# Even layer: another order of weight slabs, and seven mixed tiles rounded into the recurrence's buffers

**Profile.** One profiled execution on the slowest core, in us unless ns is written; L12 is line 12 of the kernel. 1 busy time (PEld: TensorE's weight loads), 2 busy tenths in 40 slices (PEclk: granted clock), 3 DMA queues, 4 the chain that ended last, 5 costly groups with the idle time before them and its releaser, 6 DMA issues.

```text
span 2214.2 us, 29462 instructions
## 1 busy us (share of the span) xinstructions
PE 2056.8 (93%) x12698; PEld 1665.6 (75%) x12698; DVE 1157.4 (52%) x1547; ACT 804.8 (36%) x1086; POOL 89.9 (4%) x61
## 2 busy tenths in 40 slices
PE   6998789999999999878799999999999979799886
PEld 5786587888888887648688888887777768588665
DVE  7355645543444535555454334467666642553853
ACT  3245523322223324552332222244545442333232
POOL 4010110000000001012000000000000000200000
PEclk9999999999999999988999999999999989899988
DMA  5220001222322322001022232233222222132010
GB/s 200 105 79 1 31 12 57 95 83 98 114 90 79 110 104 74 6 1 41 21 95 95 85 115 95 73 122 120 76 96 76 95 76 84 41 114 77 1 39 38
DMA packets 25472, 166.81 MB, mean 75 GB/s; under 512 B 2816, under 2 KB 3072, under 8 KB 9472
## 3 DMA queue, kind: packets, MB, share of 16 engines
q1 hardware_dynamic: 25344, 164.93, 21.5%
HBM read 162.82 MB, written 2.10 MB: 74 GB/s over the span
## 4 chain that ended last, share of the span: by engine, by line
PE 79%; DVE 11%; ACT 7%; issue 3%; DMA 0%; POOL 0%; DVEq 0%; SPq 0%; ACTq 0%; POOLq 0%
PE bank L582 22%; PE bank L584 22%; PE bank L583 21%; PE bank L608 4%; PE bank L822 3%; DVE ring_low L1696 2%; PE bank L729 2%; ACT ring_high L1235 1%; PE bank L716 1%; DVE arena L2174 1%; ACT arena L1498 1%; PE bank L1156 1%; PE bank L836 1%; PE bank L791 1%; ACT arena L1353 0%
## 5 line engine op out<-in xcount | busy, mean ns | idle before, releaser
L582 PE MATMUL bank<-arena_split,ring_high 128*128 128x512 f32 x2252 | 892.8, 396 | 57.8 <-DVE ring_low L1696 40.8
L583 PE MATMUL bank<-arena_split,ring_high 128*128 128x512 f32 x2252 | 882.2, 392 | 0.0
L584 PE MATMUL bank<-arena_split,ring_low 128*128 128x512 f32 x2252 | 881.8, 392 | 0.0
L582 PEld LDWEIGHTS bank<-arena_split,ring_high 128*128 128x128 f32 x2252 | 426.4, 189 | 161.9 <-DVE ring_low L1696 35.2
L583 PEld LDWEIGHTS bank<-arena_split,ring_high 128*128 128x128 f32 x2252 | 426.5, 189 | 92.2 <-issue 4.3
L584 PEld LDWEIGHTS bank<-arena_split,ring_low 128*128 128x128 f32 x2252 | 426.1, 189 | 89.6
L1696 DVE TENSOR_TENSOR ring_low<-ring,ring_high 128x2048 fp32r<-128x2048 f32 (+3 forms) x161 | 344.3, 2140 | 160.3 <-ACT ring_high L1235 159.5
L1235 ACT ACTIVATE ring_high<-ring 128x2048 fp32r<-128x2048 f32 (+3 forms) x161 | 284.3, 1768 | 385.6 <-PE bank L584 383.1
L1253 ACT ACTIVATE arena<-bank 128x512 f32<-128x512 f32 x72 | 43.1, 599 | 259.6 <-DVE bank L1677 259.5
L1204 ACT ACTIVATE arena<-bank 128x512 f32<-128x512 f32 (+3 forms) x113 | 58.4, 532 | 182.7 <-PE bank L584 98.0
L1677 DVE TENSOR_TENSOR bank<-bank,rstd 128x512 f32<-128x512 f32 x72 | 50.2, 697 | 89.9 <-PE bank L584 89.9
(11 more groups left out here) (288 smaller groups left out, 1833.0 us busy)
## 6 DMA issues: line engine op xcount, KB each, us to landing
ring<-slabs_in SPq DMA_DIRECT2D x122, 1024.0 KB, 4.9
ring<-slabs_in SPq DMA_DIRECT2D x32, 704.0 KB, 4.1
con<-con_in SPq DMA_DIRECT2D x1, 2176.0 KB, 10.1
h<-x_in SPq DMA_DIRECT2D x4, 512.0 KB, 8.4
out<-h SPq DMA_DIRECT2D x4, 512.0 KB, 2.6
ring<-slabs_in SPq DMA_DIRECT2D x3, 512.0 KB, 3.5
ring<-slabs_in SPq DMA_DIRECT2D x2, 768.0 KB, 4.7
arena<-gates_in SPq DMA_DIRECT2D x1, 1536.0 KB, 8.8
```

The lines of the kernel that those rows point to most:

```text
L582: pe.matmul(out, weight[0], right[0], start=start, stop=False)
L583: pe.matmul(out, weight[0], right[1], start=False, stop=False)
L584: return pe.matmul(out, weight[1], right[0], start=False, stop=stop)
```

**Starting point.**

| what | value |
|---|---|
| median of three runs | 2214.17 us (2213.06 to 2217.23) |
| the profiled execution: its own time / its span | 2215.99 us / 2214.2 us |
| TensorE matmuls busy | 2056.8 us (93%) |
| VectorE / ScalarE busy | 1157.4 us (52%) / 804.8 us (36%) |
| chain that ended last | PE 79%, DVE 11%, ACT 7%, issue 3% |
| one slab of 1 MB, high half on ScalarE (L1235) / low half on VectorE (L1696), in tile 7 | 1.91 us / 2.29 us |
| the even layer's first gate matmuls start | 1509.21 us |
| the last slab of tile 7 is followed by the rounding of sixteen mixed tiles | from 1786.85 us |

**Computes.**

```python
def even_layer(x, norm_pre, norm_post, w_in, conv_w, conv_b, gate_w, gate_b, lam, sc_w, w_out):
    h = rmsnorm(x, norm_pre)
    proj = h @ w_in
    xa, za, xb, gb, gc, zb = split(proj)                 # 1024 columns each
    ua = centred_dwconv(xa, conv_w, 2) + conv_b
    ya = rg_lru(ua, ..., False) + rg_lru(ua, ..., True)  # sigmoid gates from ua @ gate_w,
    ya = ya * silu(za)                                   # then a scan over the tokens each way
    yb = gb * centred_dwconv(gc * xb, sc_w, 1)
    yb = yb * silu(zb)
    y = concatenate([ya, yb]) @ w_out
    return x + rmsnorm(y, norm_post)
```

**Modification.** The slab order becomes `xa_za0`, and then for each `m`: `xb_gc(m)`, `xa_za(m+1)`, `gb_zb(m)`. For `m` above 0 the gate matmuls come ahead of `xb_gc(m)`. VectorE and ScalarE take the work of a tile in a matching order. The high halves of mixed tiles 8 to 14 go into the buffers 26 to 30, 47 and 48, which the recurrence used; the rounding is cut into four parts around the last tile's `zb` work, and output slab 0 is finished before slab 1 starts.

```diff
+    plan.append(("even_xa_za0", tile2))
     for m in range(DT):
-        plan.append((f"even_xa_za{m}", tile2))
         plan.append((f"even_xb_gc{m}", tile2))
+        if m < DT - 1:
+            plan.append((f"even_xa_za{m + 1}", tile2))
         plan.append((f"even_gb_zb{m}", tile2))
...
-        EVEN_ORDER = (8, 9, 10, 11, 12, 13, 14, 0, 1, 2, 3, 4, 5, 6, 15, 7)
+        EVEN_ORDER = (8, 9, 10, 11, 12, 13, 14, 0, 1, 2, 3, 4, 5, 6, 7, 15)
+        EVEN_HIGH = [HN_HIGH + k for k in range(2 * DT)]
+        EVEN_HIGH[8:15] = 26, 27, 28, 29, 30, 47, 48
...  TensorE
+            pair("even_xa_za0", [("xa", 0), ("za", 0)], ["dve", "act"], parts_step, norm_sum_both)
             for m in range(DT):
-                pair(f"even_xa_za{m}", [("xa", m), ("za", m)], ["dve", "act"], parts_step if m == 0 else None,
-                     norm_sum_both if m == 0 else None)
+                if m:
+                    rg_gates(m)
                 pair(f"even_xb_gc{m}", [("xb", m), ("gc", m)], ["dve", "dve"])
-                rg_gates(m)
+                if m == 0:
+                    rg_gates(0)
+                if m < DT - 1:
+                    pair(f"even_xa_za{m + 1}", [("xa", m + 1), ("za", m + 1)], ["dve", "act"])
                 pair(f"even_gb_zb{m}", [("gb", m), ("zb", m)], ["dve", "act"])
-            mix = dict(zip(EVEN_ORDER, parts([HN_HIGH + k for k in EVEN_ORDER], EVEN_ORDER)))
-            held = []
-            for m in range(2):
-                ...  (slabs 0 and 1: all but the last two k, then the last two k of both)
-            for m in range(2, DT):
+            mix = dict(zip(EVEN_ORDER, parts([EVEN_HIGH[k] for k in EVEN_ORDER], EVEN_ORDER)))
+            for m in range(DT):
                 w = split_tiles(split_slab(f"even_out{m}"), 0, 2 * DT)
-                split_gemm(("eo", m), "act", [w[k] for k in EVEN_ORDER], [mix[k] for k in EVEN_ORDER])
+                split_gemm(("eo", m), "act", [w[k] for k in EVEN_ORDER], [mix[k] for k in EVEN_ORDER],
+                           parts_step if m == 0 else None)
...  ScalarE
+            gate_silu(0)
+            for m in range(DT):
                 prepare(f"even_xb_gc{m}")
-                prepare(f"even_gb_zb{m}")
                 recurrence(m)
-                if m:
-                    act.wait_ge(silu_used, cnt.next(silu_used))
-                scaled_silu(("zb", m), A(25)[:, 0, :])
...
+                if m < DT - 1:
+                    prepare(f"even_xa_za{m + 1}")
+                    prepare(f"even_gb_zb{m}")
+                    gate_silu(m + 1)
+                    if m:
+                        act.wait_ge(silu_used, cnt.next(silu_used))
+                    scaled_silu(("zb", m), A(25)[:, 0, :])
+            prepare(f"even_gb_zb{DT - 1}")
+            act.wait_ge(silu_used, cnt.next(silu_used))
+            act.wait_ge(gated_ready, cnt.next(gated_ready))
+            for k in EVEN_ORDER[0:7]:
+                mix_high(k)
+            act.wait_ge(psum_ready, finished(("zb", DT - 1)))
+            act.wait_ge(mix_even_ready, cnt.next(mix_even_ready, 2))
+            for k in EVEN_ORDER[7:11]:
+                mix_high(k)
+            scaled_silu(("zb", DT - 1), A(25)[:, 0, :])
+            for k in EVEN_ORDER[11:15]:
+                mix_high(k)
+            prepare("even_out0")
+            act.wait_ge(silu_used, cnt.next(silu_used))
+            mix_high(EVEN_ORDER[15])
...  VectorE
+            convolved(0)
+            for m in range(DT):
+                c, yb = A(24)[:, 0, :], A(DT + m)[:, 0, :]
+                prepare(f"even_xb_gc{m}")
+                short_conv_input(m)
+                if m:
+                    gated_inputs(m)
+                    short_conv(m)
+                else:
+                    short_conv(m)
+                    gated_inputs(m)
+                gated(m)
+                if m < DT - 1:
+                    prepare(f"even_xa_za{m + 1}")
+                    convolved(m + 1)
                 prepare(f"even_gb_zb{m}")
-                gated(m)
                 dve.wait_ge(psum_ready, finished(("gb", m)))
                 b = bank(("gb", m))
                 tt(yb, b[:, :], c, MUL).then_inc(cnt.up(dve_released), 1)
+                last = m == DT - 1
+                if last:
+                    for k in EVEN_ORDER[0:7]:
+                        mix_low(k)
                 scale_bank(("zb", m))
-                dve.wait_ge(cnt.sem, cnt.value)
+                dve.wait_ge(*taken(("gb", m)))
                 tt(yb, yb, rstd[:, :], MUL).then_inc(cnt.up(dve_done), 1)
+                if last:
+                    for k in EVEN_ORDER[7:11]:
+                        mix_low(k)
                 ...
                 tt(yb, yb, A(25)[:, 0, :], MUL).then_inc(cnt.up(silu_used), 1)
-            for k in EVEN_ORDER:
-                low(k, A(k)[:, 0, :], HN_HIGH + k)
+            for k in EVEN_ORDER[11:15]:
+                mix_low(k)
+            prepare("even_out0")
+            mix_low(EVEN_ORDER[15])
```

More of the change, by code:

```diff
@@ L1037, in rg_gates @@
                     gemm(("gate_ri", m, n // 2, n % 2), "act", rows, [w], [A(19 + m % 2)[:, 0, :]])
+            pair("even_xa_za0", [("xa", 0), ("za", 0)], ["dve", "act"], parts_step, norm_sum_both)
             for m in range(DT):
-                pair(f"even_xa_za{m}", [("xa", m), ("za", m)], ["dve", "act"], parts_step if m == 0 else None,
-                     norm_sum_both if m == 0 else None)
+                if m:
+                    rg_gates(m)
                 pair(f"even_xb_gc{m}", [("xb", m), ("gc", m)], ["dve", "dve"])
-                rg_gates(m)
+                if m == 0:
+                    rg_gates(0)
+                if m < DT - 1:
+                    pair(f"even_xa_za{m + 1}", [("xa", m + 1), ("za", m + 1)], ["dve", "act"])
                 pair(f"even_gb_zb{m}", [("gb", m), ("zb", m)], ["dve", "act"])
-            mix = dict(zip(EVEN_ORDER, parts([HN_HIGH + k for k in EVEN_ORDER], EVEN_ORDER)))
-            held = []
-            for m in range(2):
+            mix = dict(zip(EVEN_ORDER, parts([EVEN_HIGH[k] for k in EVEN_ORDER], EVEN_ORDER)))
+            for m in range(DT):
                 w = split_tiles(split_slab(f"even_out{m}"), 0, 2 * DT)
[L1051 to L1062, removed]
-            for m in range(2, DT):
-                w = split_tiles(split_slab(f"even_out{m}"), 0, 2 * DT)
-                split_gemm(("eo", m), "act", [w[k] for k in EVEN_ORDER], [mix[k] for k in EVEN_ORDER])
+                split_gemm(("eo", m), "act", [w[k] for k in EVEN_ORDER], [mix[k] for k in EVEN_ORDER],
+                           parts_step if m == 0 else None)
             norm_sum("even_post")
@@ L1511, in recurrence, with gate_silu @@
                     f(A(48 + d)[:, 0, :], A(48 + d)[:, 0, :], ACT.Sqrt).then_inc(cnt.up(ebuf_used), 1)
-            for m in range(DT):
-                prepare(f"even_xa_za{m}")
+            def gate_silu(m):
                 if m >= 2:
@@ L1518, in _, with mix_high @@
                 scaled_silu(("za", m), A(21 + m % 2)[:, 0, :])
+            def mix_high(k):
+                high(EVEN_HIGH[k], A(k)[:, 0, :])
+            gate_silu(0)
+            for m in range(DT):
                 prepare(f"even_xb_gc{m}")
-                prepare(f"even_gb_zb{m}")
                 recurrence(m)
-                if m:
-                    act.wait_ge(silu_used, cnt.next(silu_used))
-                scaled_silu(("zb", m), A(25)[:, 0, :])
-            for k in EVEN_ORDER:
[L1526 to L1529, removed]
+                if m < DT - 1:
[20 more added lines that the diff above has]
+            mix_high(EVEN_ORDER[15])
             act.preload_act_table_set(ROOTS)
@@ L2154, in _, with gated_inputs @@
             dve.wait_ge(cnt.sem, cnt.value)
-            def gated(m):
+            def gated_inputs(m):
                 ua = A(19 + m % 2)[:, 0, :]
@@ L2167, in gated @@
                     stt(t, A(26 + 2 * d)[:, 0, :], 1.0, t, ADD, MUL).then_inc(cnt.up(sqrt_ready), 1)
+            def gated(m):
                 for d in range(2):
@@ L2175, in gated @@
                                                   MUL, ADD).then_inc(cnt.up(gated_ready if d else dve_done), 1)
+                dve.wait_ge(gated_ready, m + 1)
                 dve.wait_ge(cnt.sem, cnt.value)
@@ L2179, in gated, with convolved @@
                 tt(A(m)[:, 0, :], A(50)[:, 0, :], A(21 + m % 2)[:, 0, :], MUL).then_inc(cnt.up(mix_even_ready), 1)
-            for m in range(DT):
+            def convolved(m):
                 ua = A(19 + m % 2)[:, 0, :]
-                prepare(f"even_xa_za{m}")
                 scaled(("xa", m), xa[:, 2:2 + T])
@@ L2190, in _, with short_conv_input, short_conv @@
                     stt(ua, xa[:, k:k + T], pr("conv_w", k * DT + m), ua, MUL, ADD).then_inc(cnt.up(conv_ready if k == 3 else dve_done), 1)
-                c, yb = A(24)[:, 0, :], A(DT + m)[:, 0, :]
-                prepare(f"even_xb_gc{m}")
+            def short_conv_input(m):
```

(7 more changed lines are left out.)

**Outcome.** About level: a run takes 0.26% less time than it did.

The changed kernel takes 2207.94 us in the median of 13 runs (2203.39 to 2213.73), the kernel before 2213.51 us in 13 runs beside them: a ratio of 0.9974 (95% interval 0.9964 to 0.9984), 5.6 us faster. The profiled execution took 2208.53 us, its records span 2206.8 us.

The account below looks back on a forecast made before the run. TensorE was taken to bound the even layer. Removed waits and clock loss (8.6 + 4.1 + 6 + 2.0, about 21 us), less 4 and 9 given back, made 8 us faster: 2206 us, between 2198 and 2215.

Parts of the forecast that it names:

- The two waits behind tile 7 go, with the low clock after them: 8.6 + 4.1 + 6 us: Behind tile 7: TensorE's waits for the first rounded mixed tile (8.6) and output slab 2 (4.1) go, plus 6 us clock.
- the 79 us row: Profile stretch behind tile 7 in the kernel before, where TensorE's clock was read as 0.05 below full, some 4 us.
- Seven tiles rounded early: Behind tile 7: seven mixed tiles are rounded early, helping remove the waits; remaining rounding runs serially on VectorE, 0.6 us each.
- 4 us of short waits given back in output slab 0: Output slab 0: serial rounding, the last silu and slab 1's split (2.3 us) give back 4 us in short waits.
- Short waits in the middle tiles: 2.0 us: Even layer's middle tiles: six short TensorE waits for a slab's low half, about 0.33 us each, go; 2.0 us gained.
- A new wait in tile 0, since the slab's split stands behind the recurrence: 6 us, 9 with the clock: Tile 0: `gb_zb0`'s low half stands behind `gated(0)`; TensorE waits 6 us, plus 2 to 4 of clock, say 9.
- The way to the other side: `gb_zb` late in tiles 1 to 6 as well: Tiles 1 to 6: scans ending 2 us late cost 20 us, giving 2226 us; slower by over 0.2%: 0.13.
- Sum: 8 us: Whole kernel: about 21 us gained, less 4 in output slab 0 and 9 in tile 0, 8 us faster.

**Why the prediction came out near the time, and the step that it lacked.**

The change gains about 12 us in the even layer, and about half of that is lost again in the odd layer, which follows and which it does not touch. From the even layer's first gates to the odd layer's gate products the kernel went from 446.8 to 435.1 us; from there to the end it went from 258.2 to 264.6 us (267.7 in a second profile), because TensorE ran some 17 us of products at 0.59 of its clock in place of 1.00, so that the same 115 matmuls and what goes with them took 27.8 us in place of 21.4. The median fell from 2213.5 to 2207.9 us.

Step by step, as the prediction put them:

- *The two waits behind tile 7 go, with the low clock after them: 8.6 + 4.1 + 6 us.* Right, but for the clock, which was worth 5.0, as the 79 us row it was read from runs past the end of the output slabs. Both waits are gone, and output slabs 1 to 7 run without a gap at 1.00; the slow clock had cost 3.2 us over slabs 0 and 1 (24.95 us for 96 matmuls at 0.227) and 1.8 over the others (67.2 for 288). The two have different causes: with the kernel before changed only so that output slab 0 is finished ahead of slab 1, the 8.6 us wait stayed, the 4.1 us wait and the clock behind it went, and the even layer was 6.6 us shorter. The 8.6 us go because tile 7's recurrence now lies under four products: with the new order of slabs the wait was 1.6 us even when the rounding was put back.
- *Seven tiles rounded early.* A small share: with the rounding put back behind the last products, the first wait grew from 0.85 to 1.62 us, and the way to the even layer's last norm from 365.0 to 365.3. In the changed kernel VectorE came to the first of these low halves at 1781.02 us, just when the last product ahead of the output ended (1781.00), so only the high halves were early. VectorE makes a low half in 0.61 us and TensorE uses it for 0.68, so that of these seven only the first is waited for.
- *4 us of short waits given back in output slab 0.* 2.7 us of waits; counted by gaps between matmuls about 3.5.
- *Short waits in the middle tiles: 2.0 us.* Too small: a tile went from 36.7 to 36.1 us, nearly 4 us in all.
- *A new wait in tile 0, since the slab's split stands behind the recurrence: 6 us, 9 with the clock.* Right in kind, 4.6 us, 7.0 with the clock. With that split moved ahead of the recurrence the stretch from tile 0's gates to tile 1's fell from 32.2 to 25.2 us at full clock.
- *The way to the other side: `gb_zb` late in tiles 1 to 6 as well.* It did not come about; each of these tiles takes 36.09 us without a wait.
- *Sum: 8 us.* For the even layer 11.6 were measured: 10.6 up to its last norm, mostly since tile 0 cost 2 us less and the middle tiles gave 2 us more, and 1.0 behind the norm, where nothing was changed. The step that failed was not said in words: that all behind the even layer keeps its time. The odd layer lost 6.4 us, and this was nearly made up by the gain that had been put 3.6 us too small and by 2.1 us saved ahead of the change, in code that is the same. So the time came out at 2208 for 2206 us by two misses, which is luck.

The low clock in the odd layer does not come with the change as such. The changed kernel with 5.45 us of useless products in a middle tile reached the odd layer that much later, ran it in 258.1 us, at full clock in the piece that had been slow, and took 2206.2 us, no longer than without them. The kernel with tile 0's split moved ahead took 2194.8 us, with the odd layer at 258.3. With 6.8 us of useless products in place of the lost time, at full clock and with no wait in tile 0, it took 2205.9 us in the median, and its profile has the odd layer at 264.7. But its 12 runs fall into two groups, six at 2199 to 2204 us and six at 2208 to 2218, with the profiled one among these, so the useless products bring the loss back only in some runs.

Nor does the time since the start decide alone. The odd layer's first gate products came at 1936.55, 1941.75 and 1942.19 us in the three profiles that lose, and at 1935.90, 1938.82, 1946.31, 1948.01 and 1955.97 us in the five that do not. What sorts all eight is the place in the work at which TensorE's granted clock last rose from 0.50 to 1.00 ahead of these products: 25.9, 26.0 and 26.3 us before them in the three, 25.4 to 25.7 us in the five. This is read from eight profiles after the event, and no run set that place by itself, so it is not shown to be the cause. The Trainium skill, "TensorE: Matmul & The Clock Gate", Part 1, "What's actually happening", says that the window in which TensorE's activity is judged runs freely and isn't reset when a kernel starts, and that the point at which the clock changes therefore depends on where in it the first matmul falls. By that rule one kernel can come out either way from run to run, and the two groups of runs agree.

How often each kernel pays stays open, as only profiled runs have a trace. The medians suggest that the changed kernel mostly does: it was timed twice and gained 5.6 and 7.2 us, where the profiles have 11.6 and 12.9 us saved up to the odd layer.

**What to carry to other kernels.**

When a change shifts all later work by some microseconds, compare the untouched stages too, with their granted clock: here one that is made of short products and waits changed by 6.4 us, more than the 5.6 us by which the median fell, and a median mixes both. Look at the single runs as well: where they fall into two groups, one profile stands for one of them. When an order puts a slab's split behind a chain, look at the first pass of the loop by itself: there the products that hide the chain in later passes are missing, and moving one split in it was worth 7.0 us in tile 0. Two output slabs held open together free their slots together, so the next slab's split starts late; finishing one first took a 4.1 us wait and the low clock behind it away.

**What the runs showed of the hardware.**

After nearly the same busy time (13.25 and 13.29 us of 17.20, granted clock 0.90 in both), TensorE was granted 0.59 of its clock, mostly its lower level, 1.2 GHz, over 16.7 us in the changed kernel, and 1.00 for the same products in the kernel before, though it was busy in 16.66 of the 16.7 us; 28 matmuls of 128x64 then took 5.87 us, where later ones at 2.4 GHz took 3.07. Adding 24 full matmuls (5.45 us) far ahead of that stretch left the median where it was (2206.2 against 2207.7 us). In eight profiles the low level came there when the clock's last rise lay 25.9 us or more ahead of the odd layer's first gate products (three profiles), and not when it lay 25.7 us or less ahead (five).
